# Gated delta rule in a hybrid transformer kernel: subtraction and block transpose of one direction ahead of the other direction's on VectorE

## The chip, the cores and the metric

The kernel runs on one core of a Trainium2 chip. The metric is the device time of one execution in microseconds (us); lower is better. Times are given as the median of several runs.

## The reference, cut to what matters

The reference is a two-layer backbone with DeltaNet, Hyena and window attention groups, followed by a dense feed-forward net in layer 0 and by eight experts in layer 1. The change lies in the DeltaNet group, where each chunk of 64 tokens needs the solution of a unit triangular system, for two directions (forward and backward) and six heads:

```
def gated_delta_chunked(q, k, v, g, beta, s0):
    ...
    a_mat = jnp.where(strict, jnp.einsum('bhncd,bhnsd->bhncs', kb, k) * decay, 0.0)
    rhs = jnp.concatenate([v * beta[..., None], kb * jnp.exp(gcum)[..., None]], axis=-1)
    sol = lax.linalg.triangular_solve(a_mat + jnp.eye(DN_CHUNK, dtype=jnp.float32), rhs, left_side=True, lower=True, unit_diagonal=True)
    u, w = sol[..., :D], sol[..., D:]
    ...
    def step(s, inp):
        qk_i, qd_i, kd_i, u_i, w_i, gt_i = inp
        v_new = u_i - jnp.einsum('bhck,bhkv->bhcv', w_i, s)
        o_i = jnp.einsum('bhck,bhkv->bhcv', qd_i, s) + jnp.einsum('bhcs,bhsv->bhcv', qk_i, v_new)
        s = s * gt_i[..., None, None] + jnp.einsum('bhck,bhcv->bhkv', kd_i, v_new)
        return s, o_i

def delta_bidirectional(ctx_in, lat_in):
    ...
    ox_f, _ = gated_delta_chunked(qx, kx, vx, gx[:, :, 0], bx[:, :, 0], s_f)
    ox_b, _ = gated_delta_chunked(flip(qx), flip(kx), flip(vx), flip(gx[:, :, 1]), flip(bx[:, :, 1]), s_b)
    return oc_f + flip(oc_b), ox_f + flip(ox_b)
```

## The kernel before, in words

The program is written engine by engine, and each engine executes its instructions in the order in which they are written. Semaphores order the engines among each other, and also two instructions of one engine where the second reads what the first wrote. Each layer goes through stages (projection, Hyena, attention, delta rule, output projection, feed-forward); at the end of most stages all engines meet at a barrier (`end_phase`).

**The delta stage.** In each of the two layers there are four steps (`STEPS`), `i` = 0 to 3. A step treats 128 tokens (two chunks of 64, in the two halves of the partitions) for both directions, `d` = 0 and 1, with six heads. In step `i` the inverse of the triangular matrix of that step is built, while the states of step `i - 1` are carried on in between (`chain`), and the scores and decays of step `i + 1` are prepared (`more`).

**The inverse.** It grows by doubling of blocks. `XT` holds the transposed inverse of both directions, `Xm` the same with its 32x32 blocks transposed by VectorE (`V.transpose`, L2122). `first_inverse` makes blocks of 2, then five levels follow (`UPPER`). A level `lv` is a round trip between TensorE and VectorE, for each direction:

1. TensorE `level_b` (L994): 24 matmuls of `aq` with `Xm` into PSUM bank `d`, after the semaphore `x_turned` says that `Xm` of this direction is there.
2. VectorE `masks` (L2111): the product times a mask into `Bl`, after `b_ready`.
3. TensorE `level_pt` (L1006): 24 matmuls of `Bl` with `XT` into PSUM bank `2 + d`, after `b_masked`.
4. VectorE `subtract_xt` (L2129): `XT` minus that product, after `pt_ready`; it increments `xt_done`.
5. VectorE `turn_x` (L2122): the block transpose of `XT` into `Xm`, after `xt_done`; it increments `x_turned`, for which `level_b` of the next level waits.

After level 5 there is no transpose; `turn_w` (L1022) on TensorE uses `XT`. The first transposes of a step (`turn_x(i, 0)`) follow `first_inverse`.

**What is put in between.** On TensorE, after `level_b` of each level comes other work: `scores` (L982), `decays` (L964, L970), `new_values` (L1039, L1052), `updates` (L1068), `outputs` (L1081, L1092), `row_decays` (L1106), and after `level_pt` a second, shorter piece (L1052, L1068, or three transposes of tokens at L955 in step 0). On VectorE, `update` (L2152), `fade` (L2142) and `scale_scores` (L2087) stand between a level's transposes and the masks of the next level, or ahead of a subtraction at level 4.

Of the kernel before, what the change touches and what calls it, by code (L numbers as in the profile page):

```python
# [45 lines left out]
UPPER = LEVELS - 1  # L46
# [105 lines left out]
def build(nc, a, out):  # L152
    with ExitStack() as ctx:
# [3 lines left out]
        def sem(name):  # L157
            return ctx.enter_context(nc.semaphore(name))
# [26 lines left out]
        def carve(at, *shape):  # L185
            n = int(np.prod(shape))
            assert at + n <= WORK, (at, shape)
            v = work[:, at:at + n]
            if len(shape) == 2:
                v = v.rearrange("p (a b) -> p a b", a=shape[0])  # L190
            elif len(shape) == 3:
                v = v.rearrange("p (a b c) -> p a b c", a=shape[0], b=shape[1])
            return v, at + n
# [50 lines left out]
        Xm, at = carve(at, DIRS, HW)  # L244
        XT, at = carve(at, 2, DIRS, HW)
# [116 lines left out]
        xt0_ready = sem("xt0_ready")  # L362
        b_ready, b_masked = sem("b_ready"), sem("b_masked")
        x_turned = sem("x_turned")
        pt_ready, xt_done = sem("pt_ready"), sem("xt_done")
# [275 lines left out]
        def off_block(ap, lv, d, by_source, heads=None):  # L641

            b = 1 << lv
            at = 0 if by_source == (d == 0) else b
            dims = [[2 * b, CHUNK // 2 // b], [1, b]]
            return spread(ap, at, *([] if heads is None else [[CHUNK, heads]]), *dims)

        def packed(ap, lv, heads=None, step=CHUNK // 2):

            b = 1 << lv  # L650
            dims = [[b, CHUNK // 2 // b], [1, b]]
            return spread(ap, 0, *([] if heads is None else [[step, heads]]), *dims)

        def count_of(layer, i, per, k=0):

            return (layer * STEPS + i) * per + k + 1
# [7 lines left out]
        def wants_o(layer, i):  # L664
            return not (layer == N_LAYERS - 1 and i < 2)
# [11 lines left out]
        def x_of(layer, i):  # L677
            return (layer * STEPS + i) % 2
# [1152 lines left out]
        def _(ve):  # L1831
            link = Link(ve, dve_chain)
            V = nc.vector
# [244 lines left out]
            def delta(layer, lo):  # L2078
# [27 lines left out]
                def masks(i, lv):  # L2106
                    if i == 0 and lv == 1:
                        ve.wait_ge(zeroed, 2 * layer + 1)
                    for d in range(DIRS):
                        ve.wait_ge(b_ready, count_of(layer, i, 2 * UPPER, 2 * (lv - 1) + d))  # L2110
                        V.tensor_tensor(off_block(Bl[:, (lv - 1) * DIRS + d, :], lv, d, True, DN_HEADS),  # L2111
                                        packed(ps[d][:, 0:HW // 2], lv, DN_HEADS), packed(MASK(lv, d), lv, DN_HEADS, 0),
                                        ALU.mult).then_inc(b_masked, 1)

                def turn_x(i, lv):

                    for d in range(DIRS):
                        if lv:
                            ve.wait_ge(xt_done, count_of(layer, i, 2 * UPPER, 2 * (lv - 1) + d))
                        else:  # L2120
                            ve.wait_ge(xt0_ready, count_of(layer, i, 2, d))
                        V.transpose(Xm[:, d, :], XT[:, x_of(layer, i), d, :]).then_inc(x_turned, 1)  # L2122

                def subtract_xt(i, lv):

                    for d in range(DIRS):
                        ve.wait_ge(pt_ready, count_of(layer, i, 2 * UPPER, 2 * (lv - 1) + d))
                        x = off_block(XT[:, x_of(layer, i), d, :], lv, d, False, DN_HEADS)
                        V.tensor_tensor(x, x, packed(ps[2 + d][:, 0:HW // 2], lv, DN_HEADS),  # L2129
                                        ALU.subtract).then_inc(xt_done, 1)  # L2130

                def fade(i, sub):

                    c = 2 * i + sub
                    ve.wait_ge(last_ready, count_of(layer, i, 2, 1))
                    if c:
                        ve.wait_ge(state_ready, chunk_no(layer, i, sub, STATES) - 1)
                    else:
                        ve.wait_ge(zeroed, 2 * layer + 2)
                    if i and sub == 0 and wants_o(layer, i - 1):  # L2140
                        ve.wait_ge(o_ready, o_no(layer, i - 1, 1))
                    return link.later(V.tensor_tensor(  # L2142
                        states[:, (c + 1) % 3].rearrange("p d (j v) -> p (d j) v", j=PAIRS),
                        states[:, c % 3].rearrange("p d (j v) -> p (d j) v", j=PAIRS),
                        spread(ends[:, :, :, :], sub * PAIRS, [2 * PAIRS, DIRS], [1, PAIRS], [0, HEAD]), ALU.mult))
# [19 lines left out]
                for d in range(DIRS):  # L2165
                    for odd in range(2):
                        scale_scores(0, d, odd)
                first_inverse(0)
                turn_x(0, 0)
                for i in range(STEPS):  # L2170
                    more, chain = i + 1 < STEPS, i > 0
                    if chain:
                        faded = fade(i - 1, 0)
                    masks(i, 1)
                    subtract_xt(i, 1)
                    turn_x(i, 1)
                    masks(i, 2)
                    subtract_xt(i, 2)
                    turn_x(i, 2)
                    if chain:  # L2180
                        update(i - 1, 0, faded)
                        faded = fade(i - 1, 1)
                    if more:
                        scale_scores(i + 1, 0, 0)
                    masks(i, 3)
                    if more:
                        scale_scores(i + 1, 0, 1)
                    subtract_xt(i, 3)
                    turn_x(i, 3)
                    masks(i, 4)  # L2190
                    if more:
                        scale_scores(i + 1, 1, 0)
                        scale_scores(i + 1, 1, 1)
                    subtract_xt(i, 4)
                    turn_x(i, 4)
                    masks(i, 5)
                    if chain:
                        update(i - 1, 1, faded)
                    if more:
                        first_inverse(i + 1)  # L2200
                        turn_x(i + 1, 0)
                    subtract_xt(i, 5)
                    if chain and wants_o(layer, i - 1):
                        add_outputs(i - 1)
                i = STEPS - 1
# [32 lines left out]
            for layer in range(N_LAYERS):  # L2238
# [9 lines left out]
                for n in range(len(kinds)):  # L2248
# [7 lines left out]
                    elif kinds[n] == "dn":  # L2256
                        i = in_tiles[n - 2][1]
                        last = conv(qkv[:, i, :], ps[n % 4], 0, V_DNC, 0, i, DN_TILES)
                    else:
                        i = in_tiles[n - 2][1]  # L2260
# [11 lines left out]
                hyena(layer, lo)  # L2272
                attention(layer)
                delta(layer, lo)
                for n in range(KT):
                    ve.wait_ge(mix_ready, layer * KT + n + 1)
# [268 lines left out]
```

## Time and profile before

| | |
|---|---|
| median of 3 runs | 2577.79 us (2572.89 to 2581.99) |
| time of the profiled execution | 2583.93 us |
| its span from first to last instruction | 2582.1 us |
| mean granted TensorE clock over the span | 0.95 |
| TensorE busy | 2329.9 us (90%) |
| VectorE busy | 596.0 us (23%) |
| ScalarE busy | 303.0 us (12%) |
| GpSimd busy | 102.0 us (4%) |

PE stands for TensorE's matmuls, PEld for its weight loads, DVE for VectorE, ACT for ScalarE, POOL for GpSimd. A row of a timeline gives the start, the duration, the engine, the line, the operation, output and inputs with their shapes, how many instructions the row merges, and in brackets how long the engine sat idle just before and what released it. A row of busy time by stretch gives the stretch, its length, the busy time of PE, PEld, DVE, ACT and POOL with the number of instructions, the granted clock, the busy share of the DMA engines and GB/s. The granted clock is 1.00 at 2.4 GHz and 0.50 at 1.2 GHz.

### The profile page before, as it was taken

The numbers are of one execution on the slowest core, as the hardware profiler recorded it, in microseconds if no ns is written. First come the engines' busy times: TensorE is split into PE (matmuls) and PEld (weight loads), VectorE is DVE, ScalarE is ACT, GpSimd is POOL, SyncE is SP. The second block draws the span as 40 slices with busy tenths as digits, with TensorE's granted clock in tenths as the row PEclk, the third lists the DMA queues.
The fourth block names the chain that finished last, engine by engine and source line by source line (L and its number), as shares of the span: only waits on it lengthen the run. The fifth ranks groups of instructions, "written<-read, shape, count | busy, mean of one in ns | idle before, by whom it ended". The sixth has DMA issues, their size and how long they took to land. (4 is left out here: it accounts for less than half of the span.)

```text
span 2582.1 us, 35403 instructions
## 1 busy us (share of the span) xinstructions
PE 2329.9 (90%) x14611; PEld 1210.4 (47%) x14612; DVE 596.0 (23%) x1426; ACT 303.0 (12%) x631; POOL 102.0 (4%) x122
## 2 busy tenths in 40 slices
PE   6999898879999999999688879889999787889996
PEld 4443457843444444357467863334444232234433
DVE  1422534521112212333445430101011010110011
ACT  2100331111000000111131110000000000000002
POOL 0000001102000000000021100000000000000000
PEclk8999987889999999999888779999999999999998
DMA  9214780002221222223000048999989999999884
GB/s 345 68 65 165 274 261 3 4 18 78 89 81 66 81 65 91 65 65 101 30 2 3 3 180 351 413 411 414 331 310 410 412 412 411 414 410 411 305 342 179
DMA packets 211850, 525.36 MB, mean 203 GB/s; under 512 B 35682, under 2 KB 89145, under 8 KB 211338
## 3 DMA queue, kind: packets, MB, share of 16 engines
q1 hardware_dynamic: 210841, 521.13, 54.3%
q0 software_dynamic: 880, 2.36, 0.3%
q8 instruction: 100, 1.64, 0.3%
q14 instruction: 29, 0.23, 0.0%
HBM read 522.38 MB, written 1.05 MB: 203 GB/s over the span
## 5 line engine op out<-in xcount | busy, mean ns | idle before, releaser
L1236 PE MATMUL bank<-hT,ring 128*128 128x512 f32 x704 | 306.8, 597 | 3.9 <-ACT hT L1492 3.9
L1377 PE MATMUL bank<-ring,work 128*64 128x512 f32 (+2 forms) x1104 | 258.1, 534 | 20.3 <-DMA ring<-in_moe_w_gate 9.0
L1284 PE MATMUL bank<-hT,ring 128*128 128x512 f32 (+1 forms) x704 | 263.6, 535 | 0.0
L1236 PEld LDWEIGHTS bank<-hT,ring 128*128 128x128 f32 x704 | 134.7, 192 | 174.5 <-issue 173.2
L2384 DVE TENSOR_TENSOR work<-work,bank 128x512 f32<-128x512 f32 (+1 forms) x42 | 26.5, 643 | 733.2 <-PE bank L1377 733.2
L1284 PEld LDWEIGHTS bank<-hT,ring 128*128 128x128 f32 x704 | 133.3, 190 | 127.4 <-issue 122.6
L1377 PEld LDWEIGHTS bank<-ring,work 128*64 128x64 f32 (+1 forms) x1104 | 102.8, 148 | 168.2 <-issue 143.9
L1403 PE MATMUL bank<-ring,work 128*64 128x512 f32 (+1 forms) x576 | 159.6, 597 | 18.7 <-DMA ring<-in_moe_w_down 18.7
L1377 PE MATMUL bank<-work 128*64 128x512 f32 (+1 forms) x576 | 160.4, 598 | 13.3 <-DMA work<-in_moe_w_up 9.3
L1246 PE MATMUL bank<-work,ring 128*128 128x512 f32 x352 | 152.7, 592 | 0.0
L1377 PE MATMUL bank<-qz,work 128*64 128x512 f32 (+2 forms) x560 | 140.4, 554 | 10.2 <-DMA qz<-in_moe_w_gate 7.1
L1403 PEld LDWEIGHTS bank<-ring,work 128*64 128x64 f32 (+1 forms) x576 | 54.3, 148 | 122.1 <-issue 87.4
L994 PE MATMUL bank<-work 64*64 64x32 f32 x1920 | 79.1, 243 | 31.6 <-DVE work L2122 30.6
L1246 PEld LDWEIGHTS bank<-work,ring 128*128 128x128 f32 x352 | 66.9, 190 | 84.2 <-issue 68.6
L1783 ACT ACTIVATE work<-bank 128x512 f32<-128x512 f32 (+1 forms) x42 | 23.0, 562 | 704.5 <-PE bank L1377 704.5
L1377 PEld LDWEIGHTS bank<-work 128*64 128x64 f32 (+1 forms) x576 | 53.1, 148 | 107.3 <-issue 73.8
L1305 PE MATMUL bank<-hT,ring 128*128 128x512 f32 (+1 forms) x256 | 87.8, 507 | 14.8 <-POOLq L618 14.8
L1377 PEld LDWEIGHTS bank<-qz,work 128*64 128x64 f32 (+1 forms) x560 | 51.7, 147 | 96.0 <-issue 66.1
L2232 DVE SCALAR_TENSOR_TENSOR xT<-bank,mod,xT 128x256 f32<-128x256 f32 x176 | 77.0, 478 | 69.7 <-PE bank L1246 69.7
L994 PEld LDWEIGHTS bank<-work 64*64 64x64 f32 x1920 | 74.6, 163 | 37.9 <-DVE work L2122 37.0
L1403 PE MATMUL bank<-work 128*64 128x512 f32 (+1 forms) x288 | 80.8, 599 | 8.7 <-DMA work<-in_moe_w_down 8.7
L2224 DVE TENSOR_TENSOR work<-work,bank 128x512 f32<-128x512 f32 x22 | 15.2, 689 | 292.9 <-ACT work L1693 292.9
(293 smaller groups left out, 2188.8 us busy)
## 6 DMA issues: line engine op xcount, KB each, us to landing
ring<-in_moe_w_down SPq DMA_DIRECT2D x144, 512.0 KB, 14.9
ring<-in_moe_w_gate SPq DMA_DIRECT2D x126, 512.0 KB, 14.5
ring<-in_moe_w_up SPq DMA_DIRECT2D x108, 512.0 KB, 14.4
work<-in_moe_w_up SPq DMA_DIRECT2D x108, 512.0 KB, 14.8
ring<-in_w_mod SPq DMA_DIRECT2D x96, 512.0 KB, 6.5
qz<-in_moe_w_gate SPq DMA_DIRECT2D x90, 512.0 KB, 14.7
work<-in_moe_w_down SPq DMA_DIRECT2D x72, 512.0 KB, 13.4
ring<-in_w_in SPq DMA_DIRECT2D x38, 512.0 KB, 5.3
```

Of the source, the lines that this page charges most:

```text
L994: last = T.matmul(packed(ps[d][hf, h * CHUNK // 2:(h + 1) * CHUNK // 2], lv), aq[hf, a_of(layer, i), d, c_], off_block(Xm[hf, d, c_], lv, ...
L1236: last = T.matmul(ps[2 * ft + which][:, lo:N_TOK], wide(sg + which)[:, k, ft * P:(ft + 1) * P], hT[:, k, lo:N_TOK], start=(k == 0), stop=( ...
L1246: last = T.matmul(ps[4 + d % 4][:, lo:N_TOK], deep(sd)[:, ft, d * P:(d + 1) * P], act[:, par, ft, lo:N_TOK], start=(ft == 0), stop=(ft == 1))
L1284: last = T.matmul(ps[n % 4][:, t0:N_TOK], wide(s)[:, k, half * P:(half + 1) * P], hT[:, k, t0:N_TOK], start=(k == 0), stop=(k == KT - 1))
L1305: last = T.matmul(ps[n % 4][:, lo:N_TOK], wide(s)[:, k, half * P:(half + 1) * P], hT[:, k, lo:N_TOK], start=(k == 0), stop=(k == KT - 1))
L1377: last = T.matmul(ps[bank + (0 if narrow else c)][r_, 0:w], xg[:, kt, r_], tiles[:, k, c * w:(c + 1) * w], start=(kt == 0), stop=(kt == KT ...
L1403: last = T.matmul(ps[4 + half][r_, :], aT[:, r % 2, ft, 0:r_.stop - r_.start], tiles[:, f, half * 512:(half + 1) * 512], start=(r + ft == ...
L1783: last = A.activation(msil[:, c * 512:c * 512 + w], ps[c][:, 0:w], ACT.Silu)
L2224: V.tensor_tensor(act[:, par, ft, lo:N_TOK], sil[:, ft, lo:N_TOK], ps[2 * ft + 1][:, lo:N_TOK], ALU.mult).then_inc(act_ready, 1)
L2232: last = V.scalar_tensor_tensor(out=xT[:, d, c], in0=ps[4 + d % 4][:, c], scalar=mod[:, 5 * KT + d, st_:st_ + 1], in1=xT[:, d, c], op0=ALU ...
L2384: last = V.tensor_tensor(matok[:, c * 512:c * 512 + w], msil[:, c * 512:c * 512 + w], ps[2 + c][:, 0:w], ALU.mult)
```

## The change

`turn_x` is gone as a function for levels 1 to 4. Each direction's transpose now stands right behind this direction's subtraction, in `subtract_xt`, so that VectorE does subtraction 0, transpose 0, subtraction 1, transpose 1, where it did subtraction 0, subtraction 1, transpose 0, transpose 1. `turn_first` keeps the two transposes behind `first_inverse` as they were. Waits and increments of semaphores keep their values; no instruction is added or removed, and the other engines' programs are the same.

```
-                def turn_x(i, lv):
+                def turn_first(i):
 
                     for d in range(DIRS):
-                        if lv:
-                            ve.wait_ge(xt_done, count_of(layer, i, 2 * UPPER, 2 * (lv - 1) + d))
-                        else:
-                            ve.wait_ge(xt0_ready, count_of(layer, i, 2, d))
+                        ve.wait_ge(xt0_ready, count_of(layer, i, 2, d))
                         V.transpose(Xm[:, d, :], XT[:, x_of(layer, i), d, :]).then_inc(x_turned, 1)
 
                 def subtract_xt(i, lv):
@@ -2128,6 +2125,9 @@
                         x = off_block(XT[:, x_of(layer, i), d, :], lv, d, False, DN_HEADS)
                         V.tensor_tensor(x, x, packed(ps[2 + d][:, 0:HW // 2], lv, DN_HEADS),
                                         ALU.subtract).then_inc(xt_done, 1)
+                        if lv < UPPER:
+                            ve.wait_ge(xt_done, count_of(layer, i, 2 * UPPER, 2 * (lv - 1) + d))
+                            V.transpose(Xm[:, d, :], XT[:, x_of(layer, i), d, :]).then_inc(x_turned, 1)
...
-                turn_x(0, 0)
+                turn_first(0)
...
                     masks(i, 1)
                     subtract_xt(i, 1)
-                    turn_x(i, 1)
                     masks(i, 2)
                     subtract_xt(i, 2)
-                    turn_x(i, 2)
...
                     subtract_xt(i, 3)
-                    turn_x(i, 3)
...
                     subtract_xt(i, 4)
-                    turn_x(i, 4)
...
-                        turn_x(i + 1, 0)
+                        turn_first(i + 1)
```

On VectorE, in layer 0 from level 3 of step 0 to the first masks of level 5 (128x24x8 is the shape of level 3, 128x12x16 that of level 4; minus before, plus after):

```order
-L2129 TENSOR_TENSOR work<-work,bank 128x24x8 x2
-L2122 STREAM_TRANSPOSE work<-work 128x384 x2
+L2126 TENSOR_TENSOR work<-work,bank 128x24x8
+L2130 STREAM_TRANSPOSE work<-work 128x384
+L2126 TENSOR_TENSOR work<-work,bank 128x24x8
+L2130 STREAM_TRANSPOSE work<-work 128x384
 L2111 TENSOR_TENSOR work<-bank,con 128x12x16 x2
 L2087 TENSOR_TENSOR work<-bank,work 128x3x2x64 x2
```

The subtraction of direction 1 has moved behind the transpose of direction 0; the masks and the scaled scores around them stand where they stood.

On VectorE from the end of level 4 of a step that also carries the states, in the changed kernel, up to level 5:

```order
L2126 TENSOR_TENSOR work<-work,bank 128x12x16
L2130 STREAM_TRANSPOSE work<-work 128x384
L2126 TENSOR_TENSOR work<-work,bank 128x12x16
L2130 STREAM_TRANSPOSE work<-work 128x384
L2111 TENSOR_TENSOR work<-bank,con 128x6x32 x2
L2152 TENSOR_TENSOR work<-work,bank 128x384
L2097 TENSOR_TENSOR work<-work,con 128x384 x2
L2104 TENSOR_TENSOR work<-work,con 128x384 x2
L2119 STREAM_TRANSPOSE work<-work 128x384 x2
L2126 TENSOR_TENSOR work<-work,bank 128x6x32 x2
```

Level 5 (128x6x32) and the first transposes of the next step (L2119) are as before; only the four instructions at the top are in another order.

## Rows read from the trace of the kernel before

**Rows 1.** The page, busy time of the engines over the span
```profile
PE 2329.9 (90%) x14611; PEld 1210.4 (47%) x14612; DVE 596.0 (23%) x1426; ACT 303.0 (12%) x631; POOL 102.0 (4%) x122
```

**Rows 2.** Busy time by stretch: delta stage of layers 0 and 1, the stretch behind
```profile
391.00:541.00 150.00, 127.94 (x3567) 118.22 (x3567) 74.83 (x172) 17.41 (x43) 25.31 (x28) 0.84 0.01 3
1327.00:1481.00 154.00, 130.07 (x3375) 120.86 (x3375) 72.97 (x168) 17.41 (x43) 25.32 (x29) 0.78 0.01 3
...
1481.00:1540.00 59.00, 45.46 (x191) 39.28 (x192) 12.52 (x42) 10.19 (x23) 3.09 (x3) 0.80 0.46 168
```

**Rows 3.** Groups by line on PE in layer 0's delta stage (391 to 541 us)
```profile
L994 PE MATMUL bank<-work 64*64 64x32 f32 x960 | 38.1, 238 | 16.2 <-DVE work L2122 15.3 <-issue 0.7
L1006 PE MATMUL bank<-work 64*64 64x32 f32 x960 | 35.6, 228 | 0.1
L1068 PE MATMUL bank<-work 64*64 64x64 f32 x168 | 9.6, 238 | 1.8 <-ACT work L1614 1.2 <-ACT work L1627 0.6
```

**Rows 4.** Waits over the span: total us, times, longest us
```profile
PE bank L994 <- DVE work L2122: 30.6, 32, 5.5
```

**Rows 5.** Timeline of DVE, one level at the full clock (step 1, level 3)
```profile
450.26 0.35 DVE L2129 TENSOR_TENSOR work<-work,bank 128x192 f32<-128x192 f32 x1 [3.37 <-PE bank L1006]
450.96 0.35 DVE L2129 TENSOR_TENSOR work<-work,bank 128x192 f32<-128x192 f32 x1 [0.35 <-PE bank L1006]
451.23 1.03 DVE L2122 STREAM_TRANSPOSE work<-work 128x384 f32<-128x384 f32 x2
452.79 0.36 DVE L2111 TENSOR_TENSOR work<-bank,con 128x192 f32<-128x192 f32 x1 [0.53 <-PE bank L994]
453.49 0.36 DVE L2111 TENSOR_TENSOR work<-bank,con 128x192 f32<-128x192 f32 x1 [0.34 <-PE bank L994]
```

**Rows 6.** Timeline of DVE, the second of those two transposes alone
```profile
451.72 0.54 DVE L2122 STREAM_TRANSPOSE work<-work 128x384 f32<-128x384 f32 x1
```

**Rows 7.** Timeline of PEld at the same level
```profile
450.69 0.26 PEld L1052 LDWEIGHTS bank<-work 64*64 64x64 f32 x6
451.85 1.42 PEld L994 LDWEIGHTS bank<-work 64*64 64x64 f32 x46 [0.91 <-DVE work L2122]
```

**Rows 8.** Timeline of DVE, dependent instructions behind each other
```profile
278.48 0.42 DVE L1836 TENSOR_TENSOR work<-bank,con 128x256 f32<-128x256 f32 x1 [2.15 <-PEq L618]
278.94 0.42 DVE L1836 TENSOR_TENSOR work<-work,con 128x256 f32<-128x256 f32 x1
...
1413.85 0.52 DVE L2152 TENSOR_TENSOR work<-work,bank 128x384 f32<-128x384 f32 x1
1414.47 0.56 DVE L2142 TENSOR_TENSOR work<-work 128x384 f32<-128x384 f32 x1
```

**Rows 9.** Timeline of DVE, one level at the half clock (layer 1, step 3)
```profile
1440.70 0.35 DVE L2129 TENSOR_TENSOR work<-work,bank 128x192 f32<-128x192 f32 x1 [2.84 <-PE bank L1006]
1441.98 0.35 DVE L2129 TENSOR_TENSOR work<-work,bank 128x192 f32<-128x192 f32 x1 [0.92 <-PE bank L1006]
```

**Rows 10.** Timeline of PEld, first loads of L994 at levels at the half clock
```profile
404.76 0.29 PEld L994 LDWEIGHTS bank<-work 64*64 64x64 f32 x4 [0.51 <-DVE work L2122]
...
511.41 0.40 PEld L994 LDWEIGHTS bank<-work 64*64 64x64 f32 x6 [0.60 <-DVE work L2122]
...
1341.01 0.29 PEld L994 LDWEIGHTS bank<-work 64*64 64x64 f32 x4 [0.52 <-DVE work L2122]
...
1442.88 0.29 PEld L994 LDWEIGHTS bank<-work 64*64 64x64 f32 x4 [0.82 <-DVE work L2122]
```

**Rows 11.** Timeline of all engines, the end of level 4 in step 0
```profile
421.49 0.68 DVE L2129 TENSOR_TENSOR work<-work,bank 128x192 f32<-128x192 f32 x2
...
422.72 1.42 PEld L994 LDWEIGHTS bank<-work 64*64 64x64 f32 x46 [0.71 <-DVE work L2122]
```

**Rows 12.** Busy time by stretch, the same level in steps 1 and 2 of layer 1
```profile
1375.07:1384.55 9.48, 8.84 (x179) 7.90 (x177) 4.21 (x10) 0.49 (x1) 0.00 (x0) 0.64 0.01 2
1411.92:1419.85 7.93, 7.29 (x179) 6.36 (x176) 4.12 (x10) 0.49 (x1) 0.00 (x0) 0.78 0.02 4
```

## The prediction

> **What bounds the kernel now.** I read the page first: TensorE is busy 90% of the span and VectorE 23% [rows 1]. A reordering on VectorE can only pay where TensorE waits for VectorE, so I went to the two delta stages. They last 150 and 154 us; the DMA share there is 0.01, so no transfer sets their pace [rows 2]. TensorE, by its own program order, is the engine that all others follow. The groups by line say where it stands still in layer 0's stage: 15.3 us in front of the matmuls of `level_b` (L994), released by the transposes (L2122), and next to nothing elsewhere: 0.1 us before L1006, 1.8 us before L1068 [rows 3]. Over the span this wait comes to 30.6 us in 32 places, the longest 5.5 [rows 4]. That longest one stands at the start of each layer's stage, ahead of the first level, and the change leaves it alone. The rest is what can be won: 30.6 - 2 x 5.5 = 19.6 us.
>
> The stage ends at a barrier, and what follows starts from there: after layer 1's stage the expert weights begin to stream (DMA share 0.46 from 1481 us, 0.01 before it) [rows 2]. They wait for slots that the output projection frees, so a microsecond won in the stage is a microsecond off the end.
>
> **The change, part by part.** Nothing is added or removed: 80 subtractions, 80 transposes, the same waits. Levels 1 to 4 of 4 steps in 2 layers make 32 places. At each, VectorE's order goes from S0 S1 T0 T1 to S0 T0 S1 T1 (S subtraction, T transpose, the digit is the direction). No DMA and no other queue is moved past. What is new is that T0 stands directly behind the subtraction whose result it reads, and T1 too, and that S1 is queued behind the waiting T0. `level_b` of direction 1 waits for T1, and all of TensorE's later work stands behind `level_b` of direction 1. So the place is won or lost by when B1 (the 24 matmuls of direction 1) can start.
>
> Before, at the full clock, counted from the start of S0 [rows 5, 6, 7]: S1 at 0.70 us (450.26 to 450.96; it waits for TensorE), T0 at 0.97, T1 at 1.46 (0.49 behind T0), B0's first load at 1.59, which is 0.62 behind T0's start. B0 lasts 0.70 us (the masks of the two directions are 452.79 and 453.49), so B1 starts at 1.59 + 0.70 = **2.29 us**. TensorE had finished its own work at 0.69 (450.69 + 0.26 = 450.95) and sits idle for 0.91 us in its loads.
>
> After: S0 at 0, T0 at x, S1 at x + 0.49 (its product has been there since 0.70), T1 at 2x + 0.49, B1 at 2x + 0.49 + 0.62 = **2x + 1.11**. B0 starts at x + 0.62 and ends 0.70 later, at x + 1.32, which is earlier, so T1 decides. Here x is the start-to-start distance of a subtraction and the transpose that waits for it. Before, this pair does not occur without another instruction between, so I bound x:
> - lower end 0.27 us: the distance of S1 to T0, which does not depend on it (450.96 to 451.23) [rows 5];
> - an instruction that does wait for its predecessor, one that reads PSUM: 0.42 us long, its successor 0.46 behind its start, 0.04 behind its end [rows 8]. For the 0.35 us subtraction that makes x = 0.39 to 0.40;
> - upper end: the state update and the fade behind it, 0.52 us long and 0.62 apart, 0.10 behind the end [rows 8]: x = 0.455. The fade waits for several semaphores.
>
> I take 0.395, from the first dependent pair, which like ours has one wait. B1 then starts at 1.90 us, **0.39 us earlier per place**. With 0.455 it is 0.27, with 0.27 it is 0.64.
>
> A rule speaks to x. The Trainium skill, VectorE: DVE Perf Modes, section "The DRAIN you can't avoid", says of chained VectorE instructions that the semaphore between them costs nothing extra. The trace does not agree for this pair: an instruction followed by one that does not wait for it is overlapped by about 0.08 us (450.96 + 0.35 against 451.23), one followed by a dependent one has 0.04 us behind it [rows 5, 8].
>
> The 32 places are of three kinds:
> - 25 at the full clock, with S1 0.67 to 0.73 behind S0 (one with 1.03): 25 x 0.39 = 9.8 us.
> - 2 at level 4 of step 0 in each layer, where the scaled scores have held VectorE and both subtractions run at once [rows 11]: the load is at 422.72, 1.23 behind S0, so B1 starts at 1.93 before and 1.90 after. Nothing, 0 us.
> - 5 at the half clock, where S1 comes 1.28 behind S0 [rows 9]. There T0 fits into VectorE's idle time and both transposes are ready before TensorE needs them; TensorE starts B0 as soon as its own work is done. The gain is the idle time before the load: 0.51, 0.60, 0.52, 0.82 and once more 0.60 [rows 10]: 3.05 us.
>
> Sum: 9.8 + 3.05 = **12.8 us**. It stays inside the 19.6 us of idle time. Cover: the masks of the next level come later on VectorE than T1 in any case, the update, fade and scaled scores move forward with T1, and the work that TensorE does between `level_b` and `level_pt` hides them. What is late next: at each place TensorE still idles, first about 0.3 us for T0 and then 0.2 us for T1.
>
> The clock. In the stages it is granted at 0.84 and 0.78 [rows 2], so (1 - 0.84) x 2 x 150 + (1 - 0.78) x 2 x 154 = 116 us pass at 1.2 GHz. The price of low clock is in one level that occurs twice: 9.48 us at 0.64 and 7.93 us at 0.78 [rows 12]. That is 6.8 against 3.5 us at 1.2 GHz, and 1.55 us longer: 0.46 us for each us of low clock. No row tells how much low clock goes when idle time goes. The ends I take are 28 us more of it, which would cancel the sum, and 17 us less; I take 3.4 us less, 1.6 us, near no change, since what goes is spread over 30 places of some tenths of a us each.
>
> Against the profiled execution (2583.9 us, span 2582.1) the sum gives 2583.9 - 12.8 - 1.6 = 2569.5 us. That execution lies 6.1 us above the median of the runs, 2577.8; against the median the forecast is **2563.4 us**.
>
> **The rivals.**
> - *Clock gives more back.* The idle time before `level_b` is what lets the clock fall, and with half of it gone, 17 of the 116 us of low clock go (7.8 us): 2577.8 - 12.8 - 7.8 = 2557 us. For it: the clock is low in 38% of the two stages, although TensorE is busy 85% of them [rows 2]. Against: other idle time stays. The Trainium skill, TensorE: Matmul & The Clock Gate, Part 1, says that the throttled state is the default and that activity releases it; by that rule the sign is this rival's; no row here shows it by itself. Chance 0.18.
> - *The wait costs nothing.* x is 0.27: 25 x 0.64 + 2 x 0.27 + 3.05 = 19.6 us, and 1.6 for the clock: 2556.6 us. Against it stand the dependent pairs [rows 8]. This is the skill's rule on the DRAIN named above. Chance 0.05.
> - *The own wait eats the gain.* If a VectorE instruction that waits for its direct predecessor pays as much as a result that crosses from TensorE to VectorE: B0's last load ends at about 452.55 and the mask starts at 452.79, 0.24 us [rows 5, 7]. Then x = 0.35 + 0.24 = 0.59, B1 starts at 2.29 as before, the 25 places give nothing, the two at level 4 lose 0.36 each, the five give 3.05: 2575.5 us, no measurable change. For it: no row shows this pair itself. Against: the dependent pairs, with 0.04 and 0.10 [rows 8]. Chance 0.12.
> - *Slower: the clock falls more often.* The one idle stretch before `level_b` is split in two, and all of TensorE's work shifts against the moments at which the clock changes. At 0.46 us each, 28 us more at 1.2 GHz take back the gain, and from 44 us more the kernel is slower by over 0.3%: 2577.8 - 12.8 + 20.2 = 2585 us. Against: 116 us are low now, and less idle time should not make 160 of them. Chance 0.03.
>
> That the order on the engine changes as described is plain from the listing ahead; that it could be without effect because TensorE is not the bound is excluded by its idle time [rows 3].
>
> **How the numbers follow.** The forecast has 0.62, the rivals 0.18, 0.05, 0.12 and 0.03. 0.3% is 7.7 us, about what a measurement of this kernel can tell from no change. The forecast and the two faster rivals lie beyond it, but x at its upper end (25 x 0.27 + 3.05 = 9.8 us) with a little bad luck in the clock falls short: I put 0.04 of the forecast's 0.62 there. Faster 0.81, within 0.3% 0.16, slower 0.03. The range reaches down to the two faster rivals with the 4.9 us by which the fastest run lies under the median, 2552, and up past the upper end of x (2568.0 without help of the clock) to most of the third rival: 2574.
>
> **What would show it.** In the profile after: transposes 0.39 to 0.40 us behind their subtraction, S1 0.49 behind T0, the first load of L994 about 1.02 us behind S0 where it is 1.59 now. The masks of direction 0 come about 0.57 earlier and those of direction 1 0.39, so they are 0.88 apart where they are 0.70. The idle time before L994 falls from 15.3 to about 10 us in layer 0, and the two stages shrink by 6 us each, with little change between them. Wrong would be: a gap over 0.1 us behind the subtraction; a stage that shrinks less than the sum of its places, which would mean that another wait takes over (before L1068 or L1106, on ScalarE's or VectorE's results); or a granted clock in the stages under 0.84 and 0.78.

## The result, and the profile after

| | before | after |
|---|---|---|
| median | 2577.44 us | 2548.89 us |
| fastest to slowest of 6 runs | 2572.89 to 2584.49 | 2543.74 to 2551.59 |
| profiled execution (span) | 2583.93 us (2582.1) | 2547.98 us (2546.2) |
| granted clock, mean | 0.95 | 0.959 |

The kernel is faster: the ratio is 0.9879, with an interval of 0.9866 to 0.9893. That is 28.6 us by the medians, where 14.4 were forecast, and the time lies 3 us under the low end of the range.

The page of the kernel after, busy time of the engines, against [rows 1]:

```profile
PE 2311.1 (91%) x14611; PEld 1194.4 (47%) x14612; DVE 598.3 (23%) x1426; ACT 302.1 (12%) x631; POOL 101.9 (4%) x122
```

The same instructions, and TensorE is busy 19 us less with them. Work that has not changed has become shorter, so its clock was higher. The two delta stages of the kernel after, busy time by stretch (columns as in [rows 2]; the last three are the granted clock, the DMA share and the GB/s):

```profile
391.00:524.00 133.00, 119.45 (x3567) 110.42 (x3567) 75.85 (x172) 17.34 (x43) 25.24 (x29) 0.91 0.01 4
1310.00:1450.00 140.00, 123.67 (x3375) 114.64 (x3375) 74.22 (x168) 17.53 (x44) 25.38 (x29) 0.83 0.01 3
```

They last 133 and 140 us where they had 150 and 154 [rows 2], so 31 of the 35.9 us between the two profiled spans went inside them. The other 5 lie behind the second stage, where the program is unchanged and its length differs by as much between other profiles (1096 us in this one, 1101 before, 1098 to 1104 in e1 to e8). TensorE's busy time in the two stages fell by 8.5 and 6.4 us, and the clock rose from 0.84 to 0.91 and from 0.78 to 0.83. Worked out as in the prediction, (1 - 0.91) x 2 x 133 + (1 - 0.83) x 2 x 140 = 72 us pass at 1.2 GHz, where it was 116: **44 us less**.

That is a comparison of two single executions, and the low clock differs between executions of one kernel. Worked out in the same way from the span and the mean granted clock of each execution, over its whole span, 38 executions of the kernel before (on the three chips of the experiments) have 231 to 269 us at 1.2 GHz, with medians of 237, 245 and 247 us per chip. The six of the kernel after have 198 to 214, median 209. The profiled execution of before has about 260, so it is one of those with much low clock. By the medians the change took about **36 us** of it and not 44. The 38 executions also give a price without any edit: an execution with one us more at 1.2 GHz is **0.39 us** longer (a line through those of each chip, with a standard error of 0.03).

The groups by line on PE in layer 0's stage of the kernel after, against [rows 3]:

```profile
L994 PE MATMUL bank<-work 64*64 64x32 f32 x960 | 37.6, 231 | 7.8 <-DVE work L2119 5.5 <-DVE work L2130 1.9 <-issue 0.3
L1006 PE MATMUL bank<-work 64*64 64x32 f32 x960 | 34.4, 226 | 0.0
...
L1068 PE MATMUL bank<-work 64*64 64x64 f32 x168 | 8.7, 224 | 1.8 <-ACT work L1614 1.2 <-ACT work L1627 0.6
```

and its waits over the whole span, against [rows 4]:

```profile
PE bank L994 <- DVE work L2119: 11.0, 2, 5.5
...
PE bank L994 <- DVE work L2130: 3.6, 19, 0.3
```

The two waits of 5.5 us at the start of the stages now stand on a line of their own (L2119) and are what they were. Of the other 19.6 us, 3.6 are left as idle time in front of a row of loads. No other wait has taken their place: L1006 and L1068 stand as before.

One level of the kernel after at the full clock, the same step and level as [rows 5], timeline of DVE:

```profile
446.98 0.35 DVE L2126 TENSOR_TENSOR work<-work,bank 128x192 f32<-128x192 f32 x1 [1.52 <-PE bank L1006]
447.37 0.58 DVE L2130 STREAM_TRANSPOSE work<-work 128x384 f32<-128x384 f32 x1
447.87 0.32 DVE L2126 TENSOR_TENSOR work<-work,bank 128x192 f32<-128x192 f32 x1
448.22 0.58 DVE L2130 STREAM_TRANSPOSE work<-work 128x384 f32<-128x384 f32 x1
448.94 0.36 DVE L2111 TENSOR_TENSOR work<-bank,con 128x192 f32<-128x192 f32 x1
449.79 0.36 DVE L2111 TENSOR_TENSOR work<-bank,con 128x192 f32<-128x192 f32 x1 [0.50 <-PE bank L994]
```

and of PEld at the same level, against [rows 7]:

```profile
447.41 0.26 PEld L1052 LDWEIGHTS bank<-work 64*64 64x64 f32 x6
448.00 1.57 PEld L994 LDWEIGHTS bank<-work 64*64 64x64 f32 x46 [0.33 <-DVE work L2130]
```

Counted from S0 (446.98): T0 at 0.39, S1 at 0.89, T1 at 1.24, the first load of `level_b` at 1.02 where it was 1.59. The masks start at 1.96 and 2.81, where they stood at 2.53 and 3.23 [rows 5]: direction 0 gains 0.57 us, direction 1 gains 0.42. The second wait of TensorE, for T1, is in no bracket. It is inside the row of the loads: the same 46 loads take 1.57 us instead of 1.42, 0.15 more. So B1 starts at 1.02 + 0.70 + 0.15 = **1.87 us** where it was 2.29. That also says why the idle time before L994 shows as 7.8 us in layer 0 and not as the forecast 10: the part for T1 counts as work of L994.

A level at the half clock after, step 0 level 1, timeline of all engines, against the first of [rows 10], with the matmuls of L955 in both kernels (the last line is of before):

```profile
402.65 0.36 DVE L2126 TENSOR_TENSOR work<-work,bank 128x192 f32<-128x192 f32 x1 [3.23 <-PE bank L1006]
403.05 0.58 DVE L2130 STREAM_TRANSPOSE work<-work 128x384 f32<-128x384 f32 x1
403.81 0.50 PEld L955 LDWEIGHTS bank<-con,qz 128*128 128x128 f32 x3
403.82 0.90 PE L955 MATMUL bank<-con,qz 128*128 128x128 f32 x3
...
404.65 2.00 PEld L994 LDWEIGHTS bank<-work 64*64 64x64 f32 x36 [0.33 <-issue]
...
403.75 0.90 PE L955 MATMUL bank<-con,qz 128*128 128x128 f32 x3
```

T0 is ready before TensorE has finished its own work, as forecast, but the loads of L994 start 0.33 us behind those of L955. The idle time is that of the loads alone: by the profile, in which the ends of matmuls are modelled, TensorE's matmuls of L955 run until 404.72 (403.82 + 0.90), so TensorE itself is not idle. It was nearly so before: its matmuls of L955 ended at 404.65 (403.75 + 0.90), 0.11 us ahead of the load at 404.76, where the loads alone showed 0.51. The loads are 2.00 us behind S0, before it was 2.18 (S0 was at 402.58, the load at 404.76): 0.18 us won, not 0.51. Of the five levels that were at the half clock, only this one of each layer still is; the other three run at the full clock now.

### The profile page after: what moved, and what is told of

The parts are those of the page before. It is cut to its first block and busy times, and to the rows that moved or that the text cites. A ratio compares the mean times of both kernels' runs of the same rounds, so it can differ in the third digit from the quotient of the medians.

```text
span 2546.2 us, 35403 instructions
## 1 busy us (share of the span) xinstructions
PE 2311.1 (91%) x14611; PEld 1194.4 (47%) x14612; DVE 598.3 (23%) x1426; ACT 302.1 (12%) x631; POOL 101.9 (4%) x122
## 5 line engine op out<-in xcount | busy, mean ns | idle before, releaser
L1783 ACT ACTIVATE work<-bank 128x512 f32<-128x512 f32 (+1 forms) x42 | 22.9, 561 | 704.6 <-PE bank L1377 704.6
L994 PE MATMUL bank<-work 64*64 64x32 f32 x1920 | 77.4, 235 | 15.3 <-DVE work L2119 11.0
L994 PEld LDWEIGHTS bank<-work 64*64 64x64 f32 x1920 | 71.1, 152 | 23.1 <-DVE work L2119 11.5
```

What stands on the lines that cost most here:

```text
L994: last = T.matmul(packed(ps[d][hf, h * CHUNK // 2:(h + 1) * CHUNK // 2], lv), aq[hf, a_of(layer, i), d, c_], off_block(Xm[hf, d, c_], lv, ...
L1783: last = A.activation(msil[:, c * 512:c * 512 + w], ps[c][:, 0:w], ACT.Silu)
```

## Theories, and two tools for the experiments

After the result I held these two:
- **Clock theory.** Of the 31 us, 11 to 13 are the order itself (B1 0.42 earlier per place), and the rest is TensorE's clock: less idle time before `level_b` leaves less low clock, at about 0.4 us for each us of it.
- **Rival, order alone.** The places won more than their first levels show (a shorter step elsewhere, a stall that moved), and the clock is only a by-product.

The two come apart where idle time before `level_b` goes *without* the order being touched. For that I added a helper of matmuls on constants into columns of a PSUM bank that nobody reads:

```
+                def keep_busy(n, bank=0):
+                    for _ in range(n):
+                        T.matmul(ps[bank][0:CHUNK, HW:HW + CHUNK], con[0:CHUNK, K_ID:K_ID + CHUNK],
+                                 con[0:CHUNK, K_ID:K_ID + CHUNK], start=True, stop=True)
```

In kernels with the helper, lines below it are 6 to 13 further down: its own matmuls are L990, `level_b`'s stand at L1002. The other tool is to undo or halve the change.

## Experiments

**e1: the old order, TensorE kept busy ahead of every later level.** In the kernel before:

```
                 def level_b(i, lv):
+                    if lv > 1:
+                        keep_busy(16)
```

> The order of before, but TensorE does 16 small matmuls on constants (64x64, 64 columns, into an unused part of a PSUM bank) ahead of its wait for direction 0's transpose, at levels 2 to 5. Nothing reads them. Theory 1 (about 12 us of the gain are direct, the rest came back from TensorE's clock because it idles less): the stages' time at 1.2 GHz falls from 116 us to 80 or less and the kernel gets 8 to 18 us faster, 2560 to 2569 us, though VectorE's order is unchanged. Theory 2 (the gain is direct at every place, the clock is a bystander): no faster, 2577 us or up to 3 us more.

Measured: 2583.86 us against 2577.04, ratio 1.0024 (1.0014 to 1.0034), 6.8 us slower. Both theories had missed the time; the low clock fell as the first one said. The stages of e1, busy time by stretch, and the loads at step 1 level 3 (S0 at 454.88):

```profile
391.00:545.00 154.00, 141.36 (x4083) 135.80 (x4079) 75.19 (x172) 17.60 (x44) 25.78 (x29) 0.93 0.01 4
1331.00:1485.00 154.00, 139.82 (x3887) 134.33 (x3887) 72.30 (x168) 17.36 (x43) 25.57 (x29) 0.90 0.01 3
```

```profile
455.45 1.83 PEld L990 LDWEIGHTS bank<-con 64*64 64x64 f32 x30
457.15 1.48 PEld L1002 LDWEIGHTS bank<-work 64*64 64x64 f32 x47
```

One of these matmuls (two records each) takes about 0.12 us at the full clock, so 16 of them took some 1.9 us in a gap of 0.9: the first load of `level_b` came 2.27 us behind S0 instead of 1.59. Over the 32 places of the trace the first loads come 30 us later in sum. The kernel was only 6.8 us slower, and the low clock in the stages was 52 us instead of 116; over the whole span, by the medians, 186 instead of 245. At 0.39 us each these 59 us are 23, and 30 - 23 = 7. All this points to the clock, but two things changed at once.

**e2: the new order, its gain taken away.** In the kernel after, direction 0 waits for direction 1's transpose too:

```
-                        pe.wait_ge(x_turned, count_of(layer, i, 2 * UPPER, 2 * (lv - 1) + d))
+                        pe.wait_ge(x_turned, count_of(layer, i, 2 * UPPER, 2 * (lv - 1) + 1))
```

> The changed order on VectorE, but TensorE's first group of each level waits for both directions' transposes. The groups then start at 1.87 and 2.57 us behind the first subtraction, where before had 1.59 and 2.29: 0.28 us later at 25 places, 7 us in all. Theory 1: 7 us direct and as much low clock as before or more, 2584 to 2595 us. Theory 2: 2584 us, with the clock as before. A third theory, that the order on VectorE alone is worth something: under 2577 us.

Measured: 2609.97 us, ratio 1.013 (1.0114 to 1.0146), 32.9 us slower than before and 15 us over the upper end of the first theory, so a miss of size. The stages of e2, and what `level_b` waits for over the span:

```profile
391.00:552.00 161.00, 135.85 (x3567) 126.26 (x3567) 76.61 (x171) 17.48 (x44) 24.70 (x28) 0.79 0.01 3
1337.00:1511.00 174.00, 146.30 (x3375) 136.39 (x3375) 75.42 (x168) 17.47 (x44) 24.92 (x28) 0.69 0.01 3
```

```profile
PE bank L994 <- DVE work L2130: 27.1, 32, 1.1
```

B1 now waits for T1 + 0.62 + a whole B0: 0.28 us later than before per place, some 10 us. The low clock went to 175 us, 59 more than before, and 59 x 0.4 = 24. Together 34. VectorE's new order is worth nothing by itself; it pays through TensorE starting B0 between the two transposes.

**e3 and e4: the new order at half of the levels.** In the kernel after, the transpose follows its subtraction at levels 1 and 2 only (e3), or 3 and 4 only (e4):

```
-                        if lv < UPPER:
+                        if lv in (1, 2):
...
+                    if lv < UPPER and lv not in (1, 2):
+                        for d in range(DIRS):
```

> The changed order at levels 1 and 2 only, 16 of the 32 places. Direct: 14 places at 0.42 us, 6 us. Theory 1: 6 us direct and a part of the clock's, 2560 to 2568 us. Theory 2 (every place gives the same share of the 28.6 us): 14.3 us, 2563 us; what tells them apart is the low clock in the two stages, between 72 and 116 us under theory 1, with the levels' own lengths at the full clock shortened by 0.42 us only.

> The changed order at levels 3 and 4 only, the other 16 places, two of which give nothing. Direct: 14 places at 0.42 us, 6 us. Theory 1: 2560 to 2568 us with low clock between 72 and 116 us. Theory 2: 2563 us.

Measured: e3 2560.60 us, ratio 0.9939 (0.9925 to 0.9952), 16.4 us faster; e4 2567.44 us, 0.9962 (0.9949 to 0.9975), 9.6 us faster. The stages of e3:

```profile
390.00:534.00 144.00, 126.52 (x3567) 118.45 (x3567) 75.49 (x172) 17.34 (x43) 25.17 (x28) 0.85 0.01 3
1319.00:1462.00 143.00, 123.33 (x3375) 114.68 (x3375) 73.28 (x168) 17.33 (x43) 25.28 (x29) 0.82 0.01 3
```

and of e4:

```profile
390.00:536.00 146.00, 127.82 (x3573) 118.06 (x3567) 75.22 (x172) 17.34 (x44) 25.55 (x29) 0.85 0.01 3
1320.00:1471.00 151.00, 131.38 (x3375) 121.67 (x3375) 73.48 (x168) 17.56 (x44) 24.94 (x28) 0.77 0.01 3
```

Each half has 16 places, and the order alone gives about 6 us in either. The low clock is 95 us in e3 and 113 in e4, so 21 and 3 us less than before. With 0.4 us each the sums are 14 and 7 us, against 17 and 7 us by which these stages are shorter: the half that gained more beyond its places is the one that lost more low clock. The times alone do not decide between the theories, since 2563 us was expected by the second one too. Nor do these profiles tell whether the halves add up to the whole: 21 + 3 is 24 and not 44, but they are single executions, each among those of its kernel with the most low clock. By the medians over the whole span it is 20 us less in e3 (225) and 14 in e4 (231), together 34 against 36 for the whole change, and the gains in time are 16.4 + 9.6 = 26.0 against 28.6.

**e5: e1 with a fill that fits.** The old order, with 3 matmuls per level in step 0 and 8 in the other steps:

```
+                    if lv > 1:
+                        keep_busy(3 if i == 0 else 8)
```

> The order of before, with small matmuls on constants ahead of TensorE's wait for the transposes, now few enough to fit into the idle time at the full clock: 3 in step 0, 8 in the others, at about 0.1 us each (measured in the run with 16). The groups of direction 0 should start 1.59 us behind the first subtraction, as before. Theory 1 (the gain that the sum missed is the clock's): low clock in the stages from 116 to about 55 to 70 us, so (116 - 62) x 0.46 = 25 us faster, less some us at levels still at the half clock: 2552 to 2562 us. Theory 2 (the gain is direct): 2577 us.

Measured: 2560.86 us against 2577.57, ratio 0.9935 (0.9919 to 0.9952), **16.7 us faster**. The stages of e5, and the loads at step 1 level 3 (S0 at 443.94):

```profile
389.00:526.00 137.00, 124.93 (x3783) 117.50 (x3783) 74.67 (x172) 17.42 (x44) 25.46 (x29) 0.94 0.01 4
1311.00:1453.00 142.00, 127.79 (x3604) 120.33 (x3595) 72.62 (x168) 17.55 (x44) 25.74 (x29) 0.87 0.01 3
```

```profile
444.51 0.89 PEld L990 LDWEIGHTS bank<-con 64*64 64x64 f32 x14
445.54 1.42 PEld L1002 LDWEIGHTS bank<-work 64*64 64x64 f32 x46
```

This is the run that decides. The order is the old one and the first load of `level_b` is 1.60 us behind S0 as before: nothing of the work starts earlier within a level. So it is at every place at the full clock (1.56 to 1.60, and 1.22 at level 4 of step 0); at level 1 of step 0 of each layer, still at the half clock, the fill makes it 0.31 us later. TensorE only has something to do in the gap. The stages are 25 us shorter, with 53 us of low clock instead of 116. The rival, order alone, falls. The price follows as well: 25 us for 63 us of low clock, **0.40 us each**. (The profiled execution of e5 lies 2.9 us under its median and that of before 6 us above; by the medians it is 16.7 us for 53 us, 0.32 each.)

One level shows both parts side by side. Level 2 of step 1 in layer 0, from its S0 to the S0 of level 3, busy time by stretch in the kernel before, in e5 and in the kernel after:

```profile
442.33:450.26 7.93, 7.29 (x178) 6.36 (x177) 4.12 (x11) 0.49 (x1) 0.00 (x0) 0.78 0.02 5
...
437.61:443.94 6.33, 6.33 (x195) 5.94 (x193) 4.11 (x11) 0.49 (x1) 0.00 (x0) 1.00 0.01 4
...
441.07:446.98 5.91, 5.85 (x179) 5.27 (x177) 4.21 (x11) 0.49 (x1) 0.00 (x0) 1.00 0.03 7
```

With the same order, the clock at 0.78 instead of 1.00 makes the level 1.60 us longer; at the full clock the new order makes it 0.42 us shorter. Level 3, at the full clock in all three, takes 4.96 us in the old order and 4.54 in the new: 0.42 again.

**e6, e7 and e8: no low clock left, in either order.** The fill is extended to the waits at the start of the stage (45 matmuls), ahead of `turn_w` in step 1 (14) and, in steps that compute no outputs, ahead of the wait of `row_decays` (8), each sized by the gap that is there:

```
+                keep_busy(45)
                 for i in range(STEPS):
                     more, chain = i + 1 < STEPS, i > 0
                     if chain:
+                        keep_busy(14 if i == 1 else 0)
                         turn_w(i - 1)
...
+                        keep_busy(0 if wants_o(layer, i - 1) else 8, 3)
                         pe.wait_ge(state_ready, chunk_no(layer, i - 1, 1, STATES))
```

e6 is the kernel after with all of these and 3 matmuls ahead of each later level (0 in step 0). e7 is the kernel after with the 45 at the start alone. e8 is the kernel before with all of them and 3 or 8 ahead of the levels.

> The changed order, with small matmuls in all of TensorE's longer idle times of the two stages: 45 at the start of a stage, 14 ahead of turn_w of step 1, 8 ahead of row_decays where no outputs are computed, 3 ahead of level_b in steps 1 to 3. Theory 1: low clock in the stages from 72 us to under 20, 2549 - 0.46 x 52 = 2525 us, 2520 to 2532. Theory 2: no faster than 2549 us.

> The changed order with the 45 small matmuls at the start of each stage alone. Theory 1: the 17 us of low clock at each stage's start go, 34 us x 0.46 = 15 us faster than the changed kernel, 2530 to 2540 us. Theory 2: 2549 us.

> The order of before with all the small matmuls of the run before (45, 14, 8) and 3 or 8 ahead of level_b. Both orders then run almost wholly at the full clock, so the difference of the two runs is the direct gain alone. Theory 1: the order's direct gain is 30 x 0.42 + 2 x 0.07 = 12.7 us, so this one takes 2525 + 13 = 2538 us, 2533 to 2545. Theory 2: the whole 28.6 us lie between them, over 2550 us.

| | median us | ratio (interval) | stages us | low clock us |
|---|---|---|---|---|
| before (same chip) | 2577.57 | | 150 + 154 | 116 |
| e8, old order, all filled | 2540.99 | 0.9867 (0.9849 to 0.9885) | 130 + 127 | 0 |
| after | 2548.89 | 0.9879 (0.9866 to 0.9893) | 133 + 140 | 72 |
| e7, new order, start filled | 2532.08 | 0.9828 (0.9811 to 0.9844) | 128 + 124 | 15 |
| e6, new order, all filled | 2525.96 | 0.9802 (0.9788 to 0.9817) | 125 + 121 | 0 |

The stages of e8:

```profile
389.00:519.00 130.00, 124.08 (x3884) 117.14 (x3882) 73.79 (x171) 17.58 (x44) 24.68 (x28) 1.00 0.02 4
1305.00:1432.00 127.00, 120.39 (x3718) 113.51 (x3716) 70.11 (x166) 17.34 (x43) 24.55 (x27) 1.00 0.02 4
```

of e6:

```profile
392.00:517.00 125.00, 117.92 (x3735) 109.76 (x3733) 75.15 (x170) 17.47 (x44) 24.39 (x27) 1.00 0.02 4
1301.00:1422.00 121.00, 114.00 (x3577) 106.41 (x3575) 72.24 (x167) 17.42 (x44) 24.77 (x27) 1.00 0.02 4
```

and of e7:

```profile
390.00:518.00 128.00, 118.15 (x3647) 109.60 (x3645) 75.24 (x172) 17.50 (x44) 25.07 (x28) 0.97 0.02 4
1302.00:1426.00 124.00, 112.24 (x3460) 103.64 (x3457) 72.66 (x168) 17.34 (x43) 25.57 (x28) 0.97 0.01 4
```

Three things follow. First, e8 against e6 is the change with the clock out of it: 257 - 246 = **11 us** in the stages, 15.0 by the medians. The median execution of e8 has 6 us more low clock over its whole span than that of e6 (142 and 136), 2.3 us at 0.39 each, which leaves 12.7 of the 15.0. The sum of places at the full clock says the same, 30 x 0.42 + 2 x 0.07 = 12.7 us (the last term is level 4 of step 0, 1.86 instead of 1.93). From before to after it is 28 x 0.42 + 2 x 0.18 + 2 x 0.07 = 12.3, since level 1 of step 0 stays at the half clock there. Second, the price again: e8 took 47 us off the stages for 116 us of low clock, 0.405 each; e6 against after took 27 us for 72, 0.375 each. Third, e7: the fill of one wait of 5.5 us per layer took 57 of the 72 us of low clock with it, and 21 us of the stages. 34 of the 57 are the stretch of 17 us directly behind this wait in each layer. It is the wait that the change left alone and that the prediction set aside.

**e9: e2 without the clock.** e2's edit with e6's fill, and 5 or 11 matmuls ahead of the levels instead of 0 or 3.

> The changed order on VectorE with TensorE's first group waiting for both transposes (as in the second run), now with the small matmuls in all idle times (45, 14, 8, and 5 or 11 ahead of level_b), so that the clock stays full in both stages. Theory 1 (at one clock a place is worth what the start of direction 1's group moves): 30 places at 0.28 us later than the order of before and 2 at 0.64, 9.7 us, so 2541 + 10 = 2551 us, 2546 to 2556, with about 0 us of low clock in the stages. Theory 2 (the 33 us that the second run lost are the order's): 2570 us or more.

Measured: 2556.48 us against 2574.19, ratio 0.9931 (0.9917 to 0.9944), 17.7 us faster than before. The stages of e9:

```profile
391.00:530.00 139.00, 134.19 (x3972) 127.55 (x3970) 74.83 (x170) 17.34 (x43) 24.65 (x28) 0.95 0.02 4
...
1318.00:1450.00 132.00, 124.25 (x3795) 117.94 (x3792) 71.59 (x166) 17.56 (x44) 23.87 (x26) 1.00 0.01 4
```

In layer 1 the clock is full and the stage is 5 us longer than e8's 127: 15 places by 0.28 and 0.64 at level 4 of step 0 make 4.8. So the order's own price is read without the clock a second time, from the other side. Layer 0 had 14 us of low clock left at its start and is 9 us longer than e8's, against 4.8 + 14 x 0.4 = 10.4. By the medians, e9's distance to before (17.7) is 18.9 us short of e8's (36.6). Over the whole span e9 has 84 us less low clock than before on its chip (153 and 237), e8 105 less (142 and 247); the 21 us between them are worth 8.3, which leaves 10.6 for the order, where 30 x 0.28 + 2 x 0.64 = 9.7 was expected. The time is 0.5 us over the range that went with this theory.

**e10: the same fill at the two barriers behind the stage.** e6 with 40 and 42 matmuls more in layer 0 and 26 and 28 in layer 1:

```
+                keep_busy(40 if lo == 0 else 26, 3)
                 link.end_phase()
+                keep_busy(42 if lo == 0 else 28, 3)
                 link.end_phase()
```

> The changed order with all the small matmuls of the fastest run so far (2526 us), and 40 + 42 (layer 0) and 26 + 28 (layer 1) more at the two barriers behind each delta stage, where TensorE waits for ScalarE and VectorE. Theory 1: some 20 us of low clock behind the stages go, 20 x 0.4 = 8 us: 2515 to 2522 us. Theory 2: 2526 us.

Measured: 2525.01 us against 2574.19, ratio 0.9812 (0.9798 to 0.9826): no more gain than e6's 0.9802, so the 4 to 11 us that the first theory hoped for did not come. The barrier in e10, timeline of PE:

```profile
522.07 10.06 PE L990 MATMUL bank<-con 64*64 64x64 f32 x164
```

and in e6:

```profile
532.11 28.11 PE L1316 MATMUL bank<-hT,ring 128*128 128x512 f32 x59 [8.84 <-POOLq L618]
```

The two fills lasted 10.06 us in a wait of 8.84, so they were too long by 1.2 us, e1's mistake again. In layer 1, where e6 waits 5.96 us, they were too long by 6 us, since all of them ran at the half clock (granted clock 0.50 over this row); timeline of PE in e10:

```profile
1422.69 12.11 PE L990 MATMUL bank<-con 64*64 64x64 f32 x108
```

Whether a shorter fill pays there was not tried. e6 is the fastest version of the study beside it: 51.6 us under the kernel before, and by the medians 22.9 under the kernel after.

## Why the prediction was wrong in its size

- **The place** was right: what was won lies in the two stages, 31 us by the profiled executions (the one of before lay some 6 us above its median). **The bound** was not: 19.6 us of idle time before `level_b` was called all that can be won, and 28.6 came. Idle time bounds what the order gives, not what the clock gives back.
- **x, the subtraction and its own transpose**: 0.395 taken, 0.39 measured. By the Trainium skill, VectorE: DVE Perf Modes, "The DRAIN you can't avoid", the wait should have cost nothing beyond the plain distance, 0.27 [rows 5]; the trace does not agree, it is 0.12 us more.
- **B1's start**: 1.90 taken, 1.87 measured, so 0.42 per place and not 0.39. The masks are 0.85 us apart (0.88 taken). Level 4 of step 0 gained 0.07 (0 taken).
- **The half-clock places**: 3.05 us taken from the idle time before the loads [rows 10]. Where such a place is still at the half clock it gained 0.18 instead of 0.51: the idle time was that of the loads, while TensorE's matmuls of L955 still ran, until 0.11 us before the load. Idle time before a load is not idle time of TensorE. The other three are no longer at the half clock, so this term belongs to the next point.
- **The sum without the clock**: 12.8 taken; 11 (stages) to 12.7 (medians, less their difference in low clock) measured between e8 and e6. The total was near, partly by luck: the 3.05 us of the half-clock places were mostly not there, and 0.42 instead of 0.39 per place, three more places at the full clock and level 4 of step 0 made up for it.
- **The cover**: no new wait, before L1068 or elsewhere. Right.
- **The clock** is the step that failed: "I take 3.4 us less, 1.6 us, near no change, since what goes is spread over 30 places of some tenths of a us each". It was 44 us less in the profiled executions, and 44 x 0.40 = 17.6 us; with the 11 of the order that is 28.6 of the 31 in the stages. By the medians it was about 36 us less, 36 x 0.39 = 14 us; with the 12.3 of the order that is 26 of the 28.6. Even the favourable end, 17 us less, was under half of either. The price was near (0.46 taken from [rows 12], 0.375 to 0.405 measured in the stages, 0.39 between executions of one kernel); what was wrong was the amount. The reason given is what e5 refutes: gaps of some tenths of a us, repeated at 30 places, are what the clock fell for in that order. The first rival named this mechanism and gave it 0.18, with a size that was also too small and came from no row. A bound that rows do give was at hand: the whole 116 us.

The Trainium skill, TensorE: Matmul & The Clock Gate, Part 1, had the sign, as said in the rival: activity releases the throttle. The runs agree: 116 us of low clock in the stages before, 72 after, 53 with the gaps filled in the old order, 0 with all of them filled.

**Open.** How the clock picks its moments is not settled: e7 shows that in the new order one early wait weighs more than all the later ones together (57 of the 72 us), and executions of one and the same kernel differ by up to 38 us of low clock, so no run tells in advance how much an edit will take. Of the 28.6 us by the medians, some 2 are neither the order's 12.3 nor the clock's 14. Single stalls of 0.3 to 0.9 us without a releaser on TensorE ("issue"), which stand at other places in each profile, may be part of it; that is only argued.

## What to carry to other kernels

Where the granted clock of a stage is well under 1 although TensorE is busy most of the time, price an edit twice: what it takes off the path, and what low clock could go with the idle time, up to all of it. Here the two were about equal (14 us of clock and 12 of order by the medians, 17.6 and 11 in the profiled executions). Compare low clock over several executions and not between two profiles. Filling a gap with idle matmuls that end before the real work is due separates the two parts, and is an improvement by itself: 36.6 us in the old order, 51.6 with the new. Fill to just under the gap; a fill that is too long costs at every place (e1) or brings nothing (e10).

For the order on an in-order engine with two directions: hand the first result over as soon as it is there, but only if its consumer starts on it alone; e2 shows the same order with a joint wait 32.9 us slower than before.

## What was not expected of the hardware

- A stage in which TensorE is busy 85% of the time spent 38% of it at 1.2 GHz, and in the new order one wait of 5.5 us at its head decided most of what was left: with it filled, 72 us of low clock became 15 (e7).
- One us at 1.2 GHz costs 0.375 to 0.405 us in these stages, and 0.39 between executions of one and the same kernel, whose low clock ranges from 231 to 269 us over the span, where work that simply takes twice as long would make it 0.5. That part of each us is spent waiting for VectorE and ScalarE, whose times do not change, would fit; it was not tried apart.
- Idle time of the weight loads is not idle time of TensorE: behind the three 128-wide token transposes (L955) at the half clock the loads sit idle for 0.33 us while the matmuls still run.
- A 64x64 matmul with 64 columns in fp32 takes about 0.12 us at the full clock in a row of its like (16 in some 1.9 us in e1), and each has two records.
- Filling does not lift the clock at once: in e10, layer 1, TensorE was busy for 12.03 of the 12.11 us of the fill, and the clock was 0.50 throughout.
